# Sum and gate product of y in the SSD steps on VectorE instead of GpSimd

## The edit

The sum `yadd` and the gate product `ysz` of the 32 prompt steps are issued by VectorE. `yadd` stands after the copy of v and ahead of the state addition, `ysz` behind the state addition. ScalarE waits for VectorE's semaphore instead of GpSimd's, and GpSimd's `gated` goes.

```diff
--- before.py
+++ after.py
@@ -1230,7 +1230,7 @@
             a.copy(Sb[:, q * 512:(q + 1) * 512], St[:, q * 512:(q + 1) * 512]).then_inc(aq.h, aq.ev("Sb", g, q))
 
         def sq(s):
-            a.wait_ge(po.h, po.of("ysz", g, s))
+            a.wait_ge(dq.h, dq.of("ysz", g, s))
             if s:
                 a.wait_ge(sx.h, sx.of("mean", g, s - 1))
             a.activation(m["sq0"][:, :], m["ysA%d" % (s % 2)][:, :], AF.Square).then_inc(aq.h, aq.ev("sq", g, s))
@@ -1275,7 +1275,7 @@
                 if i < 4:
                     a.wait_ge(sx.h, sx.of("Rp", g, s))
                     if s >= 2:
-                        a.wait_ge(po.h, po.of("yadd", g, s - 2))
+                        a.wait_ge(dq.h, dq.of("yadd", g, s - 2))
                     ln_exp(a)
                     a.activation(m["Ep%d" % (s % 2)][:, :], ps[:, 6, :], AF.Exp).then_inc(ae.h, ae.ev("Ep", g, s))
             if 2 <= s < 18:
@@ -1766,6 +1766,18 @@
                                            m["rst%d" % (s % 2)][:, :], MUL, MUL)
             o.then_inc(dq.h, dq.ev("yout", g, s))
 
+        def yadd(s):
+            y = m["ysA%d" % (s % 2)]
+            v.wait_ge(de.h, de.of("D", g, s))
+            v.tensor_tensor(y[:, :], y[:, :], m["Ep%d" % (s % 2)][:, :], ADD).then_inc(dq.h, dq.ev("yadd", g, s))
+
+        def ysz(s):
+            i, q = s // 4, s % 4
+            v.wait_ge(dq.h, dq.of("yadd", g, s))
+            y4 = m["ysA%d" % (s % 2)][:, :].rearrange("p (b t) -> p b t", t=128)
+            v.tensor_tensor(y4, y4, mix[g][:, 16 + 4 * q:20 + 4 * q, 2 + 128 * i:130 + 128 * i], MUL
+                            ).then_inc(dq.h, dq.ev("ysz", g, s))
+
         for s in range(nstep + 3):
             i, q = s // 4, s % 4
             if s < nstep:
@@ -1776,8 +1788,12 @@
                 diagonal(s - 1)
             if s < 16:
                 vraw(i, q)
+            if 1 <= s <= 16:
+                yadd(s - 1)
             if 1 <= s <= nstep:
                 state(s - 1)
+            if 1 <= s <= 16:
+                ysz(s - 1)
             if s < 16 and q == 3:
                 vraw(i, 4)
             if 4 <= s < 19 and q < 3:
@@ -2235,23 +2251,11 @@
                 pl.tensor_tensor(h64(d), h64(d), per_head(sm[g][:, 3, i, 8 * q:8 * q + 8], 8), MUL
                                  ).then_inc(po.h, po.ev("Ste", g, s))
 
-        def gated(s):
-            i, q = s // 4, s % 4
-            y = m["ysA%d" % (s % 2)]
-            pl.wait_ge(de.h, de.of("D", g, s))
-            pl.tensor_tensor(y[:, :], y[:, :], m["Ep%d" % (s % 2)][:, :], ADD).then_inc(po.h, po.ev("yadd", g, s))
-            pl.wait_ge(po.h, po.n)
-            y4 = y[:, :].rearrange("p (b t) -> p b t", t=128)
-            pl.tensor_tensor(y4, y4, mix[g][:, 16 + 4 * q:20 + 4 * q, 2 + 128 * i:130 + 128 * i], MUL
-                             ).then_inc(po.h, po.ev("ysz", g, s))
-
         for s in range(nstep + 1):
             if s % 4 == 0 and 4 <= s <= 16:
                 pool_load(pl, 2)
             if s < nstep:
                 decayed(s)
-            if 1 <= s <= 16:
-                gated(s - 1)
 
     def pool_gate(pl, g):
         t = GT[g]
```

## The program it belongs to

```python
y_diag = jnp.einsum("bctsgr,bcsgrp->bctgrp", cb[..., None] * decay, xdt)
...
y_off = jnp.einsum("bctgn,bcgrpn,bctgr->bctgrp", cc, states_in, jnp.exp(da_cs))
y = (y_diag + y_off).reshape(bsz, nc * q, H, P)[:, :L]
...
y = y + d_skip.astype(f32)[:, None] * xs
y = y.reshape(bsz, L, SSM_WIDTH) * jax.nn.silu(z.astype(f32))
yg = y.reshape(bsz, L, SSM_GROUPS, SSM_WIDTH // SSM_GROUPS)
yg = yg * lax.rsqrt(jnp.mean(yg * yg, axis=-1, keepdims=True) + EPS)
y = yg.reshape(bsz, L, SSM_WIDTH) * norm_w.astype(f32)
```

## The kernel as it stood

| | before |
|---|---|
| median of the timed runs | 2560.83 us (2555.52 to 2561.59) |
| the profiled execution's own time | 2567.33 us |
| its span | 2565.8 us |
| TensorE busy over the span | 2301.0 us (90%) |
| VectorE busy | 1374.5 us (54%) |
| ScalarE busy | 854.0 us (33%) |
| GpSimd busy | 678.9 us (26%) |

### One profiled run, no edit

The page is one execution under the profiler, slowest core; times in us unless marked ns, Lnnn a source line. Parts: engine busy times, 40 slices in busy tenths (PEclk is TensorE's granted clock), DMA queues, the critical chain, the costliest instruction groups (busy, mean ns, idle before and its releaser), DMA issues.

```text
span 2565.8 us, 44420 instructions; the slowest of 8 cores (2536.9 to 2565.8 us)
## 1 busy us (share of the span) xinstructions
PE 2301.0 (90%) x15805; PEld 1480.0 (58%) x15905; DVE 1374.5 (54%) x2851; ACT 854.0 (33%) x1494; POOL 678.9 (26%) x733
## 2 busy tenths in 40 slices
PE   3888899988998899976999988999999999999994
PEld 1467787556545565554667534555555676446762
DVE  3657433784335844873321487688888986000113
ACT  2656442542224533552121333233333333111110
POOL 0336531550002732541200140122221220110223
PEclk9999898998999999997999998999999999999997
DMA  9777696337996973349959888866655896987997
GB/s 207 118 152 115 102 151 112 59 47 133 181 166 124 188 143 66 67 83 180 179 99 183 164 162 143 180 156 157 156 140 132 170 192 119 179 152 130 166 181 165
DMA packets 82440, 365.73 MB, mean 143 GB/s; under 512 B 9264, under 2 KB 17712, under 8 KB 57648
## 3 DMA queue, kind: packets, MB, share of 16 engines
q0 software_dynamic: 43056, 266.49, 61.5%
q1 hardware_dynamic: 34560, 79.62, 11.4%
q10 hardware_dynamic: 4608, 16.78, 1.7%
HBM read 569.47 MB, written 43.07 MB: 239 GB/s over the span
## 4 chain that ended last, share of the span: by engine, by line
PE 68%; DVE 12%; DMA 7%; issue 7%; ACT 3%; POOL 1%; POOLq 1%; SPq 0%; DVEq 0%; ACTq 0%
PE psum L906 23%; PE psum L850 10%; PE psum L929 9%; PE psum L481 7%; PE psum L564 5%; PE psum L788 4%; PE psum L611 3%; DMA t_wslot<-w_down 2%; DMA t_x1r<-x_A 1%; DVE t_caccb L1562 1%; DMA t_wv<-wsTs 1%; DMA t_xst<-xl 1%; DMA x_B<-t_mo 1%; DVE t_accw L1914 1%; DMA t_sjb<-sstT 1%
## 5 line engine op out<-in xcount | busy, mean ns | idle before, releaser
L906 PE MATMUL psum<-t_h,t_wslot 128*128 128x512 bf16 (+2 forms) x4209 | 701.4, 327 | 10.9 <-DVE t_fa L1976 9.2
L906 PEld LDWEIGHTS psum<-t_h,t_wslot 128*128 128x128 bf16 x4224 | 411.3, 97 | 300.9 <-issue 20.7
L929 PE MATMUL psum<-t_actT,t_wslot 128*128 128x321 bf16 (+1 forms) x1936 | 323.2, 328 | 10.7 <-DMA t_wslot<-w_down 9.0
L1408 ACT ACTIVATE t_fa<-psum,t_cpk 128x510 f32<-128x510 f32 (+2 forms) x264 | 175.7, 671 | 431.5 <-PE psum L906 324.6
L929 PEld LDWEIGHTS psum<-t_actT,t_wslot 128*128 128x128 bf16 x1936 | 187.8, 97 | 146.4 <-issue 15.3
L850 PE MATMUL psum<-t_mix,t_wslot 128*128 128x321 bf16 (+1 forms) x1525 | 257.2, 331 | 5.7 <-ACT t_accw L1357 3.1
L850 PEld LDWEIGHTS psum<-t_mix,t_wslot 128*128 128x128 bf16 x1536 | 151.8, 99 | 109.8 <-issue 5.3
L1965 DVE SCALAR_TENSOR_TENSOR t_fa<-psum,t_cpk,t_fa 128x510 f32<-128x510 f32 (+2 forms) x264 | 150.3, 569 | 96.7 <-ACT t_fa L1408 95.8
L2032 DVE TENSOR_TENSOR t_accf<-t_accf,t_sqf 128x510 f32<-128x510 f32 (+2 forms) x32 | 23.3, 730 | 329.5 <-ACT t_sqf L1436 329.5
L2151 POOL TENSOR_TENSOR t_cacc<-t_cacc,t_caccb 128x512 f32<-128x512 f32 (+2 forms) x88 | 116.5, 1325 | 239.4 <-DVE t_caccb L1562 142.2
L1976 DVE SCALAR_TENSOR_TENSOR t_fa<-psum,t_cpk,t_fa 128x510 f32<-128x510 f32 (+2 forms) x264 | 150.2, 569 | 18.7 <-DVE t_fa L1965 0.5
(11 more groups left out here) (307 smaller groups left out, 3572.9 us busy)
## 6 DMA issues: line engine op xcount, KB each, us to landing
t_wslot<-w_in POOLq DMA_DIRECT2D x76, 1024.0 KB, 10.9
t_wslot<-w_up POOLq DMA_DIRECT2D x62, 1024.0 KB, 10.0
t_wslot<-w_down POOLq DMA_DIRECT2D x64, 704.0 KB, 9.7
t_wslot<-w_out POOLq DMA_DIRECT2D x32, 1024.0 KB, 13.3
t_wslot<-w_v POOLq DMA_DIRECT2D x16, 1024.0 KB, 10.9
t_sj<-sstT POOLq DMA_DIRECT2D x32, 512.0 KB, 11.1
o_sst_s<-t_sj ACTq DMA_DIRECT2D x32, 512.0 KB, 7.0
t_xst<-xl SPq DMA_DIRECT2D x16, 512.0 KB, 14.9
```

The costliest lines, as they stand in the source:

```text
L906: o = pe.matmul(bk[:, 0:n], W[:, kk * 128:(kk + 1) * 128], h[:, k, c0:c0 + n], start=(k == 0), stop=(k == 15))
L929: o = pe.matmul(bk[ck][:, 0:n], W[:, k * 128:(k + 1) * 128], actT[g][:, kk, c0:c0 + n], start=(kk == 0), stop=(kk == 43))
L1408: a.activation(fa[q][z][:, o0:o0 + w], pb("fconv", g, c, z, ck)[:, 2:2 + w], AF.Identity, bias=fcw[:, ch, 3:4], scale=fcw[:, ch, 2:3]).the ...
```

## Expected

The prediction took VectorE to bound the state-space steps, TensorE close behind. Gross 0.9 us less 0.3 us relief gave 0.6 us in 24 steps, 14 us, less 1 to 2 us absorbed: 2573 us, range 2553 to 2591 us.

## Timing with the edit

The edit cost 0.79% of the run time.

The kernel after the change takes 2586.35 us (median), against 2561.59 us for the kernel before, measured together. These medians include disturbed runs; the ratio leaves them out: 1.0079 with a 95% interval of 1.0053 to 1.0105, so it is slower by 0.8%, about 20 us of 2561 (14 to 27 us by the interval).

What follows compares the result with a forecast made beforehand.

Steps and rivals of the forecast that it cites:

- the last step of each tile: State-space steps at tile ends: VectorE idles 3.34 us for TensorE, so both moved operations were forecast to be free.
- 24 of 32 steps: Prompt steps forecast to pay for the two moved operations, at 0.6 us net each, 14 us.
- The gross cost: VectorE per paying step: two operations, about 1.2 us, less half the exponentials' wait, leaving about 0.9 us.
- a wait of 0.60 us for the exponentials: VectorE's wait for ScalarE in each step; the second moved operation was forecast to fill half of it.
- what a quieter GpSimd gives back: VectorE's products with the decay: a third of their 0.9 us excess per step, 0.3 us, was forecast to go.
- The place of the sum: Sum ahead of the state addition: forecast to delay the state copy and exponentials by the full 0.6 us.
- 1 to 2 us would be absorbed outside the steps: Stage after the state-space steps: transfers that bound it were forecast to absorb 1 to 2 us of the loss.

## Review

### Why the prediction was right, and where a term of it was off

**The outcome.** Slower was forecast, by about 12 us (2573 against 2561); measured is a ratio of 1.0079 (1.0053 to 1.0105), about 20 us. The direction and the mechanism held: in the state-space steps VectorE is what the work waits for, and the change gives it two operations more per step.

**The main cause.** It is VectorE's occupied time. Each operation holds it for 0.60 us (the profile shows a duration of 0.68 us, of which the last part overlaps with the next operation). With both cut to one column and everything else as after the change, the kernel's ratio to the one before was 1.0006 (0.9970 to 1.0041). The two stretches of prompt steps, each taken from the first to the last state addition of a token group, then lasted 262.6 us together; with both operations whole they lasted 282.8 us, and before the change 261.1 us. So 20.2 of the 21.7 us in these stretches go with the work of the two operations alone; the other 1.5 us are no more than what the short operations still cost (0.14 us in each of the 22 steps that pay would be 3.1 us).

**Where it is paid.** It was said that the last step of each tile pays nothing, because VectorE idles for TensorE there. That was right: the 8 distances between state additions that hold this wait took 92.4 us before and 92.5 after. The forecast had 24 of 32 steps pay; the two stretches hold 22 such distances, which pay 21.5 us, 0.98 us each. What the first step of each group pays, ahead of the first addition, these stretches do not show.

**What the waits fill.** The gross cost was put at 0.9 us per paying step, 1.2 less half of a wait of 0.60 us for the exponentials. The size was right, its source was not. VectorE's waits in the 22 steps fell from 11.5 to 5.0 us, 0.30 us per step, most of it at the exponentials (8.1 to 3.1 us). But the 0.60 us were how long one exponential on ScalarE lasted in the chain of one step; VectorE scaled x meanwhile and waited only 0.18 us there, and 0.52 us on average. That half of the one figure met the average is luck.

**The term that was off: what a quieter GpSimd gives back.** It was said that 0.3 us per step of the hold-up of VectorE's products with the decay would go with GpSimd's two operations. Measured: no net relief after the change, and at most 0.09 us per step where VectorE was spared the work. After the change the products did fall, from 31.3 to 28.1 us in the 22 steps, but the normalized outputs rose from 31.1 to 35.8 us, so the hold-up grew by 1.5 us in all. In one step the products fell from 1.61 to 0.76 us a pair, and the four outputs rose from 1.31 to 1.93 us. With GpSimd's sum and gate product gone and VectorE's cut to one column, the 22 steps took 1.2 us more than before the change, of 3.1 us that the short operations can cost; products and outputs together took 61.6 us, where they took 62.4. It is GpSimd's other operations that hold VectorE up: with its decay of the state cut to 8 of 512 columns, the products fell from 828 to 603 ns, the outputs from 439 to 357 ns, and 18.0 us came back, 15.4 of them in the 22 steps by the shorter products and outputs alone. Without the 0.3 us the forecast sum is 24 x 0.9 = 21.6 us, against 21.7 measured; that the two agree so closely is partly luck, since it was 22 steps at 0.98 us.

The Trainium skill ("SBUF — State Buffer", section "Who interferes with whom") states that a VectorE instruction with two SBUF inputs and a GpSimd instruction that reads SBUF exclude each other, and that "Issue order, not op shape, decides who blocks." The trace agrees: before the change the products and the outputs, which read two tensors from SBUF, vary from 405 to 1260 ns and from 335 to 1137 ns, while the state addition, one input of which lies in PSUM, stays at 670 to 678 ns, also at 481.45 us with GpSimd at work from 481.08 us. And where the products follow VectorE's scaling of x at once (495.78 us), they start ahead of GpSimd's operation and it is GpSimd that takes longer, 1.36 us instead of 1.04.

**The place of the sum.** It was said that the sum pays in full because it stands ahead of the state addition, and the product only in part. Both costs show in the runs. With the sum alone on VectorE and the product back on GpSimd, the stretches grew by 12.3 us, and VectorE's waits in the 22 steps stayed at 11.1 us, of 11.5 before: 13.2 us of work paid almost in full. The product, as long as the sum, costs the remaining 9.4 us; with it the waits fell from 11.1 to 5.0 us. Whether the place alone makes the sum pay in full is open. With the sum moved behind the state addition no wait was left in the 22 steps, and they took 186.3 us instead of 190.2, but the two stretches took 283.4 us, not less than 282.8: at three other distances TensorE idled for 2.1 us and its next sixteen matmuls took 5.30 us instead of 3.62, which cost 4.6 us. In that one execution, moving the sum saved nothing in all.

**Elsewhere.** It was said that 1 to 2 us would be absorbed outside the steps. Between the two groups the cores needed 2.3 us less (429.6 to 427.3 us, means of eight cores of one execution each); that this is absorption and not scatter was not shown.

### What to carry to other kernels

Before moving work from an idle engine to a faster one, add up the faster engine's timeline in the stage where it would land: VectorE was busy for 54% of the whole span, but in the 22 steps outside the ends of the tiles it waited only 11.5 of 168.7 us, so four fifths of the work moved to it arrived in the time (21.5 of 26.4 us), although GpSimd had needed twice as long for it. When two engines hold each other up, count on relief only if the operations that collide go away; here those that stayed on GpSimd met the next suitable VectorE operation instead, and the relief moved with them. To find out what the hold-up is worth, shorten the suspected operation and read the other engine's durations.

### What was not expected of the hardware

Cutting one operation on GpSimd, the decay of the state, from 512 to 8 columns is worth almost as much as the whole change cost: 18.0 of 21.7 us for both groups, though GpSimd was busy for only a quarter of the span.

After the change TensorE's clock fell in single steps. In the kernel before, 445 to 565 us ran at full clock throughout. One such step, after. Columns: window, its length in us, TensorE's busy time and instructions, weight loads, VectorE, ScalarE, GpSimd, the granted clock, DMA share and GB/s:

```profile
482.00:485.50 3.50, 0.90 (x8) 0.34 (x6) 3.40 (x10) 0.05 (x1) 0.00 (x0) 0.99 0.05 9
485.50:492.00 6.50, 6.49 (x36) 3.96 (x37) 6.40 (x15) 3.04 (x7) 2.41 (x2) 0.74 0.00 1
492.00:501.00 9.00, 7.84 (x64) 5.09 (x62) 8.60 (x20) 3.09 (x7) 2.36 (x2) 1.00 0.01 3
```

```profile
485.51 0.59 PE L673 MATMUL psum<-t_csT,t_selp 128*128 128x128 bf16 x4 [2.61 <-DVE t_St L1757]
...
487.17 4.46 PE L611 MATMUL psum<-t_wslot,t_hA 128*128 128x512 bf16 x16
```

TensorE had been idle for 2.61 us, waiting for the delayed state addition (1.15 us in the same place before). The granted clock was then 0.74 on average over 6.5 us, so part of the stretch ran at 1.2 GHz and part at 2.4, and sixteen matmuls of the v projection took 4.46 us instead of the 3.62 of other steps on this core. It cost no time in this step, since VectorE worked through it without idling: its copy of v started at 492.19 us, straight behind its own diagonal part.

Where VectorE waits for those matmuls, it does cost time. With the sum moved behind the state addition, TensorE idled for 2.15 us in the last step of group A (1.28 us after the change), the granted clock was 0.74 in the 6 us from 577 to 583 us, the sixteen matmuls took 5.30 us instead of 3.61, and the distance between the two state additions was 1.5 us longer than after the change.
